# Experts of a hybrid trunk: rows of h gathered as quarter rows by block of 32 tokens and turned in 32x32 blocks on VectorE instead of 128x128 on TensorE

## The chip, the cores and the metric

One core of a Trainium2 chip runs the whole program, two consecutive layers of a decoder trunk. The metric is the device time of one execution in microseconds, less is better; the time before is the median of three runs.

The core's engines run side by side, each with its own list of instructions, and wait for each other through semaphores. TensorE (PE) multiplies, and can turn a tile by multiplying it with the identity; its results go to PSUM. VectorE (DVE) and ScalarE (ACT) work elementwise, VectorE can also turn blocks of 32x32. GpSimd (POOL) builds index tables and issues indirect DMAs (gathers and scatters by row), SyncE (SP) issues the plain DMAs. Sixteen DMA engines move all data between HBM and the SBUF.

## The reference, cut to what matters

```
x = x + mixer(rms_norm(x))                  # layer 0: attention and SSD heads; layer 1: convolution module
h = rms_norm(x) * g                         # 1024 tokens x 1024, float32
group = argmax(h @ w_group + b_group)       # 1 of 4 groups
e1, e2 = top 2 of the group's 8 experts     # of 32 in all
for each token and each of its 2 experts e: # gate_up: 1024 x 1024, down: 512 x 1024
    y += gate * (silu(gu[:, :512]) * gu[:, 512:]) @ w_down[e],   gu = h @ w_gate_up[e]
x = x + y
```

That makes 2048 token slots per layer, 64 for an expert on average, and 6 MB of weights for each of 32 experts in each of two layers.

## The kernel before, in words

The program runs mixer, moe(0), the convolution module (conformer) and moe(1), one after the other. Only moe and the two places that write rows of h for it are touched.

*Rows of h.* ScalarE scales each tile of x (128 tokens) by the inverse root of its mean square and stores the rows in HBM (h_rows). It writes the channels of a row in turned order, channel p * 8 + k at column k * 128 + p (turned_row, L186), because TensorE needs channels on partitions in the order in which the weights are loaded. The last tiles of the mixer and the convolution module do this in tile_rows (L621 and L2044), the last two tiles in moe (L1275).

*Router and tables (L1413 to L1625).* TensorE computes the logits, VectorE the choice of experts, the rank of each token in its expert, and a table: for each expert and each rank, the token. Experts are processed in an order by load: three fixed ones first (FIXED), then sorted ones. Each place in the order has a capacity of 64, 96 or 128 tokens; 84 blocks of 32 tokens (TB) in all per layer. Tokens beyond it go to a path at the end (over). row_index makes from the table the rows to gather: first for the three fixed experts (product SPREAD, so that gathers can start early), then, when the others are sorted, for all (TOTALS). A second table (RANKS, L1442) spread over four groups of 32 partitions gives the rows to scatter (yidx). sort_weights (L1642) writes the order of the experts; SyncE waits for it (order_ready, L1209) before it loads the weights of the fourth expert. count_overflow, place_overflow and index_overflow follow; the last one sets over_ready, for which SyncE waits before it loads the third down matrix (L1217). Weights of the first three experts (gate_up) and the first two (down) are loaded before that.

*Expert loop (L1487).* For expert q:
1. GpSimd has gathered 128 rows of h into one of three buffers (gather, L1348), 4 KB per row; rows without a token are skipped.
2. TensorE turns them, eight products of 128x128 with the identity, into PSUM (turn_tokens, L1445). VectorE multiplies by the gain and writes xT (xT_evacuate, L1627).
3. TensorE runs gate_up for each block of 32 tokens: the 32 columns of xT are the stationary operand, four of them side by side in four groups of 32 columns, each with a quarter of the weights (L1468).
4. ScalarE takes silu, VectorE the product with the up half and turns it in 32x32 blocks (hidden, L1634).
5. TensorE runs down (L1483); four groups of 32 partitions hold the four quarters of a row of y, so that ScalarE's copy (L1288) and GpSimd's scatter (L1356) work on quarter rows of 256 columns.

On TensorE the order is: gate_up of the blocks of q, turn of the rows of q + 1, down of the blocks of q. The rows of q + 4 are gathered when those of q + 1 are turned. SyncE loads gate_up into four buffers and down into three, each as soon as TensorE has finished with the expert that used the buffer (gu_done, d_done).

At the end of layer 1 the rows of y are loaded back, weighted and added to x (L1721); layer 0's are added at the start of the convolution module.

## Time and profile before

| | us |
|---|---|
| median of 3 runs | 2039.64 (2038.15 to 2040.13) |
| span of the profiled execution | 2039.7 |
| TensorE busy | 1861.9 (91%) |
| VectorE busy | 883.6 (43%) |
| ScalarE busy | 427.2 (21%) |
| GpSimd busy | 405.6 (20%) |
| expert loop of layer 1, first gate_up to last scatter issued | 1504.0 to 1999.3 |

The profile shows one execution; its own time is known by its span, from the first to the last instruction. Busy time is the union of an engine's instructions; time in which an engine waits for a semaphore is idle. In the chain of waits, each piece released the next one; "issue" is time in which the engine waited for nothing that the records name (a wait for weights that have long been asked for can look so). The DMA share is the mean busy share of the sixteen DMA engines; values just over 1 come from packets that begin in one stretch and end in the next.

### The profile page before, as it was taken

To read this page: it belongs to the slowest core of one execution; us is meant where nothing else is said; L and a number is where in the kernel's file an instruction comes from. 1 tells how busy PE (TensorE), PEld (TensorE's weight loads), DVE (VectorE), ACT (ScalarE), POOL (GpSimd) and SP (SyncE) were. 2 spreads that over 40 slices of the span, in tenths; PEclk is the share of its full clock that TensorE was granted. 3 is DMA by queue.
4 is the path that set the end of the run, shared out by engine and by line. 5 is a ranking of instruction groups with operands and counts; after the bars stand their busy time and mean duration, and the time that the engine had idled before them with its cause. 6 is when DMAs were issued, how large, how long until landed. Compare 5 with 4: busy or idle time off the path is not lost. (4 is left out here: it accounts for less than half of the span.)

```text
span 2039.7 us, 46987 instructions
## 1 busy us (share of the span) xinstructions
PE 1861.9 (91%) x20566; PEld 1141.8 (56%) x20566; DVE 883.6 (43%) x1980; ACT 427.2 (21%) x965; POOL 405.6 (20%) x524
## 2 busy tenths in 40 slices
PE   7999999999699999988959999799869999999891
PEld 5677766665466666555645444345546666655551
DVE  3666666564811211111135999893271121121114
ACT  2433332345011111110123122233401111111010
POOL 2211111012122222222122011120112222212120
PEclk9999999999699999999979999899979999999996
DMA  9300000044699999999987446413589999999997
GB/s 324 81 11 1 11 10 10 0 186 168 267 426 426 427 424 427 425 425 427 421 310 195 92 103 134 108 32 134 206 332 422 425 425 426 424 426 428 425 405 276
DMA packets 94256, 541.95 MB, mean 266 GB/s; under 512 B 23366, under 2 KB 46970, under 8 KB 76392
## 3 DMA queue, kind: packets, MB, share of 16 engines
q1 hardware_dynamic: 68376, 479.13, 57.3%
q0 software_dynamic: 23040, 51.43, 9.1%
q10 hardware_dynamic: 2640, 8.44, 1.0%
q8 instruction: 160, 2.62, 0.5%
q14 instruction: 40, 0.33, 0.1%
HBM read 504.29 MB, written 43.03 MB: 268 GB/s over the span
## 5 line engine op out<-in xcount | busy, mean ns | idle before, releaser
L1636 DVE TENSOR_TENSOR acts<-acts,ps 128x128 f32<-128x128 f32 x168 | 66.1, 393 | 781.3 <-ACT acts L1294 780.9
L1356 POOL DMA_INDIRECT y_rows<-rows_in_out,yidx x168 | 166.7, 992 | 747.3 <-ACT rows_in_out L1288 720.5
L1468 PE MATMUL ps<-wgu,xT 128*32 128x256 f32 x5376 | 297.7, 381 | 9.8 <-issue 9.7
L1468 PEld LDWEIGHTS ps<-wgu,xT 128*32 128x32 f32 x5376 | 181.7, 110 | 120.9 <-issue 13.1
L1483 PE MATMUL ps<-wd,acts 128*32 128x256 f32 x3520 | 198.6, 380 | 0.0
L1468 PE MATMUL ps<-x_res,xT 128*32 128x256 f32 x2816 | 159.2, 387 | 16.6 <-issue 16.6
L1294 ACT ACTIVATE acts<-ps 128x128 f32<-128x128 f32 x168 | 46.6, 277 | 608.0 <-PE ps L1468 608.0
L1468 PE MATMUL ps<-early_gu,xT 128*32 128x256 f32 x2560 | 146.7, 389 | 7.9 <-DVE xT L1629 4.1
L1483 PEld LDWEIGHTS ps<-wd,acts 128*32 128x32 f32 x3520 | 110.9, 110 | 74.8 <-issue 6.7
L1468 PEld LDWEIGHTS ps<-x_res,xT 128*32 128x32 f32 x2816 | 96.3, 112 | 77.6 <-issue 22.5
L2232 DVE SCALAR_TENSOR_TENSOR conv<-dd,par,conv 128x256 f32<-128x256 f32 (+1 forms) x255 | 131.4, 589 | 0.2
L1288 ACT ACTIVATE rows_in_out<-ps 128x256 f32<-128x256 f32 x168 | 64.4, 384 | 304.5 <-PE ps L1483 304.5
L1468 PEld LDWEIGHTS ps<-early_gu,xT 128*32 128x32 f32 x2560 | 85.0, 113 | 66.9 <-issue 10.1
L865 PEld LDWEIGHTS ps<-m_hT,early_gu 128*128 128x128 f32 x1024 | 116.1, 192 | 4.7 <-issue 3.3
L865 PE MATMUL ps<-m_hT,early_gu 128*128 128x128 f32 x1024 | 116.9, 275 | 0.7 <-DMA early_gu<-in_w_in 0.7
L1859 PE MATMUL ps<-c_hT,early_wd 128*128 128x512 f32 x256 | 114.4, 600 | 3.4 <-ACT sig L2020 3.2
L1895 PE MATMUL ps<-w_pw,c_hT 128*128 128x512 f32 x256 | 114.4, 602 | 1.5 <-ACT c_hT L2037 1.5
L1867 PE MATMUL ps<-c_hT,early_wd 128*128 128x512 f32 x256 | 112.5, 592 | 0.0
L1483 PE MATMUL ps<-early_wd,acts 128*32 128x256 f32 x1856 | 104.7, 380 | 0.0
L919 PE MATMUL ps<-w_out_sb,m_yT 128*128 128x512 f32 x192 | 86.3, 602 | 0.0
L1859 PEld LDWEIGHTS ps<-c_hT,early_wd 128*128 128x128 f32 x256 | 49.0, 192 | 65.4 <-issue 65.0
L1867 PEld LDWEIGHTS ps<-c_hT,early_wd 128*128 128x128 f32 x256 | 48.7, 190 | 61.2 <-issue 61.2
(354 smaller groups left out, 2225.1 us busy)
## 6 DMA issues: line engine op xcount, KB each, us to landing
wgu<-in_moe_w_gate_up SPq DMA_DIRECT2D x32, 4096.0 KB, 30.8
wd<-in_moe_w_down SPq DMA_DIRECT2D x42, 2048.0 KB, 30.4
early_gu<-in_moe_w_gate_up SPq DMA_DIRECT2D x18, 4096.0 KB, 30.7
x_res<-in_moe_w_gate_up SPq DMA_DIRECT2D x14, 4096.0 KB, 28.8
early_wd<-in_moe_w_down SPq DMA_DIRECT2D x22, 2048.0 KB, 26.4
early_wd<-in_conv_w_pw SPq DMA_DIRECT2D x22, 512.0 KB, 5.5
conv<-prod POOLq DMA_DIRECT2D x20, 512.0 KB, 4.5
x_res<-x_park SPq DMA_DIRECT2D x2, 4096.0 KB, 45.9
```

What stands on the lines that cost most here:

```text
L865: mm = pe.matmul(ps[:, bank, (t % 4) * P:(t % 4 + 1) * P], w_x[:, j, t * P:(t + 1) * P], hT[:, j, :], start=(j == 0), stop=(j == KD - 1))
L919: mm = pe.matmul(ps[:, bank, :], attn_T[p][:, j, :] if j < 4 else yT[:, j, :], w_out[:, j, 512 * half:512 * half + 512], start=(j == 0), s ...
L1288: act.activation(y[:, n % YB, :], ps[:, Y + n % 2, 0:D // 4], ACT.Copy).then_inc(y_ready, 1)
L1294: act.activation(sg[:, n % 2, :], ps[:, GU + n % 2, 0:P], ACT.Silu).then_inc(silu_ready, 1)
L1356: pool.indirect_dma_start(out=y_quarters, out_offset=bass.IndirectOffsetOnAxis(ap=yidx[:, tl, q:q + 1], axis=0), in_=y[:, n % YB, :], in_o ...
L1468: mm = pe.matmul(ps[TB * g:TB * g + TB, GU + n % 2, 0:2 * P].rearrange("p (a f) -> p a f", a=2), xT[:, q % 2, j, TB * tl:TB * tl + TB], wg ...
L1483: mm = pe.matmul(ps[TB * g:TB * g + TB, Y + n % 2, 0:D // 4], hhT[:, n % 4, TB * j:TB * j + TB], wd[q % 3][:, j, D // 4 * g:D // 4 * g + D ...
L1636: tt(hh[:, n % 2, :].rearrange("q (k f) -> q k f", k=KF), by_k(sg[:, n % 2, :]), by_k(ps[:, GU + n % 2, P:2 * P]), ALU.mult).then_inc(hh_r ...
L1859: mm = pe.matmul(ps[:, GATE, :], wg[:, p, j, :], hT[:, j, HALF * h:HALF * h + HALF], start=(j == 0), stop=(j == KD - 1))
L1867: mm = pe.matmul(ps[:, LIN + n % 2, :], wa[:, p, j, :], hT[:, j, HALF * h:HALF * h + HALF], start=(j == 0), stop=(j == KD - 1))
L1895: mm = pe.matmul(ps[:, BACK + half, :], yT[:, j, :], w_pw2[:, j, 512 * half:512 * half + 512], start=(j == 0), stop=(j == CT - 1))
L2232: ins = dve.scalar_tensor_tensor(out=out[s], in0=dd[:, s, q + k0:q + k1], scalar=par[:, c, 2 * q - 1 + s:2 * q + s], in1=out[s] if r else ...
```

## The change

Rows of h are gathered per block of 32 tokens instead of per expert. A gather takes 128 quarter rows of 1 KB: partition 32 g + t receives quarter g of the row of token t. So that a turn of 32x32 blocks yields channels on partitions, ScalarE now writes the row in another order: channel (g * 32 + l) * 8 + k at column g * 256 + k * 32 + l. VectorE turns the block (transpose of 128x256 in 32x32 blocks) straight into xT and then multiplies xT by the gain in place (prepare). TensorE turns no rows of h for the experts any more.

There are eight gather buffers of a quarter of the former width, and eight blocks of xT. prepare(n) waits for its gather and for gate_up(n - 8). Before sort_weights VectorE prepares three blocks, after it two more, and in the loop prepare(n + 5) stands behind hidden(n). GpSimd gathers eight blocks at first, then four as the buffers come free, and in the loop gather(n + 12) stands behind scatter(n).

The index tables change with it: the rows to gather are computed from the table that is spread over four groups of partitions, so SPREAD becomes four products, TOTALS goes, and one copy of the table (128x512) takes the place of three. A memset of a gather buffer goes. The path for overflow keeps whole rows and TensorE's turn, behind a copy that puts the columns in the former order.

```diff
-XB, YB = 3, 6
+XB, YB = 8, 6
+QD = D // 4
+PREPARED = 5
 def turned_row(ap):
-    return ap.rearrange("q (p k) -> q k p", k=KD)
+    return ap.rearrange("q (g l k) -> q g k l", g=4, k=KD)
+def stored_row(ap):
+    return ap.rearrange("q (g k l) -> q g k l", g=4, k=KD)
...
 # ScalarE, tile_rows in the mixer (alike in moe and the convolution module)
-act.activation(staged[:, D * i:D * i + D].rearrange("q (k p) -> q k p", k=KD), turned_row(x[:, i, :]), ACT.Copy, scale=k.m_rstd[:, i:i + 1])
+act.activation(stored_row(staged[:, D * i:D * i + D]), turned_row(x[:, i, :]), ACT.Copy, scale=k.m_rstd[:, i:i + 1])
...
 # GpSimd
-            pool.memset(xg[:, XB - 1, :], 0.0).then_inc(zeroed, 1)
-            link(pool.iota(iota_i[:], [[TB // 2, 2], [TB, P // TB], [1, TB // 2]], base=0, channel_multiplier=0))
+            def gather(n):
+                q, tl = blocks_of[n]
+                pool.indirect_dma_start(out=xg[:, n % XB, :], out_offset=None, in_=h_quarters,
+                                        in_offset=bass.IndirectOffsetOnAxis(ap=hidx[:, tl, q:q + 1], axis=0), ...)
...
-            for q in range(XB):
-                gather(q)
+            for n in range(XB):
+                gather(n)
             pool.wait_ge(y_index, 1)
+            def gather_next(n):
+                if n < NB:
+                    pool.wait_ge(xg_turned, n - XB + 1)
+                    pool.wait_ge(gathered[n % XB], 16 * (n // XB))
+                    gather(n)
+            for n in range(XB, XB + PREPARED - 1):
+                gather_next(n)
+            for n in range(NB):
+                scatter(n)
+                gather_next(n + XB + PREPARED - 1)
...
 # TensorE
-            pe.matmul(ps[:, SPREAD, 0:FIXED], tabT[:], fold[:, 0:FIXED], start=True, stop=True).then_inc(spread, 1)
-            pe.wait_ge(tab_ready, 3)
+            for b in range(P // TB):
+                mm = pe.matmul(ps[:, SPREAD, b * FIXED:(b + 1) * FIXED], tabT_rows[:, b, :], fold[:, 0:FIXED], start=True, stop=True)
+            mm.then_inc(spread, 1)
             pe.wait_ge(fold_ready, 1)
-            pe.matmul(ps[:, TOTALS, 0:NE], tabT[:], fold_sorted[:], start=True, stop=True).then_inc(spread, 1)
...
             def gate_up(n):
+                pe.wait_ge(xT_ready, n + 1)
-                    pe.wait_ge(xT_ready, 2 * q + 2)
-                                       xT[:, q % 2, j, TB * tl:TB * tl + TB],
+                                       xT[:, n % XB, j, :],
...
-            turn_expert(0)
             for q in range(NE):
                 for n in range(first_of[q], last_of[q] + 1):
                     gate_up(n)
-                if q + 1 < NE:
-                    turn_expert(q + 1)
                 for n in range(first_of[q], last_of[q] + 1):
                     down(n)
...
 # VectorE, tables
-            dve.tensor_copy(tabT[:], ps[:, TABLE, 0:P]).then_inc(tab_ready, 1)
+            dve.tensor_copy(tabT_rows[:].rearrange("p b (g t) -> p b g t", g=4),
+                            ps[:, TABLE, 0:P].rearrange("p (b t) -> p b t", t=TB).unsqueeze(2).to_broadcast([P, P // TB, 4, TB])).then_inc(tab_ready, 1)
...
             dve.wait_ge(spread, 1)
-            row_index(ps[:, SPREAD, 0:FIXED], 0, FIXED)
+            row_index(ps[:, SPREAD, 0:P // TB * FIXED], 0, 0, FIXED)
-            for half in range(2):
-                dve.tensor_copy(tabT_rows[...], ...).then_inc(tab_ready, 1)
...
+            link(tt(cmp[:], cmp[:], eid[:, :].unsqueeze(1).to_broadcast([P, NE, NE]), ALU.mult))
             dve.wait_ge(spread, 2)
-            row_index(ps[:, TOTALS, FIXED:NE], FIXED, NE)
-            link(tt(cmp[:], cmp[:], eid[:, :].unsqueeze(1).to_broadcast([P, NE, NE]), ALU.mult))
-            dve.wait_ge(spread, 3)
-            link(ts(empty_y[:], rows, 0.0, float(PAD), ALU.is_equal, ALU.mult))
-            link(stt(out=yf[:], in0=rows, scalar=4.0, in1=empty_y[:], op0=ALU.mult, op1=ALU.add))
+            dve.wait_ge(h_index, 1)
+            row_index(ps[:, RANKS, 0:P // TB * NE], 0, FIXED, NE)
             ts(yidx[:], yf[:], quarter[:, 0:1], None, ALU.add).then_inc(y_index, 1)
...
 # VectorE, experts
+            def prepare(n):
+                dve.wait_ge(gathered[n % XB], 16 * (n // XB + 1))
+                if n >= XB:
+                    dve.wait_ge(gu_done, n - XB + 1)
+                dve.transpose(xT[:, n % XB, :, :].rearrange("p k t -> p (k t)"), xg[:, n % XB, :]).then_inc(xg_turned, 1)
+                dve.wait_ge(xg_turned, n + 1)
+                tt(xT[:, n % XB, :, :], xT[:, n % XB, :, :], g_exp[:, :].unsqueeze(2).to_broadcast([P, KD, TB]), ALU.mult).then_inc(xT_ready, 1)
...
+            for n in range(CAP[0] // TB):
+                prepare(n)
             sort_weights()
-            dve.wait_ge(turned, 1)
-            xT_evacuate(0, CAP[0], xT_ready)
+            for n in range(CAP[0] // TB, PREPARED):
+                prepare(n)
             count_overflow()
             place_overflow()
             for n in range(NB):
                 hidden(n)
-                if n == last_of[q] and q + 1 < NE:
-                    dve.wait_ge(turned, q + 2)
-                    xT_evacuate((q + 1) % 2, CAP[q + 1], xT_ready)
+                if n + PREPARED < NB:
+                    prepare(n + PREPARED)
                 if n == 0:
                     index_overflow()
```

## Rows read from the trace of the kernel before

**Rows 1.** The page, parts 2 and 3: slices of 51 us, and a queue.

```profile
PE   7999999999699999988959999799869999999891
...
GB/s 324 81 11 1 11 10 10 0 186 168 267 426 426 427 424 427 425 425 427 421 310 195 92 103 134 108 32 134 206 332 422 425 425 426 424 426 428 425 405 276
...
q0 software_dynamic: 23040, 51.43, 9.1%
```

**Rows 2.** Windows of 10 us: busy us by engine (count), clock, DMA share, GB/s.

```profile
1490.00:1500.00 10.00, 4.88 (x45) 3.95 (x45) 9.29 (x29) 0.00 (x0) 3.95 (x3) 0.50 0.40 148
...
1560.00:1570.00 10.00, 10.00 (x180) 6.08 (x176) 2.82 (x8) 1.04 (x4) 0.00 (x0) 1.00 0.99 408
...
1850.00:1860.00 10.00, 6.14 (x86) 3.65 (x80) 0.00 (x0) 0.77 (x2) 3.04 (x3) 0.83 1.03 435
```

**Rows 3.** Chain of waits, layer 1: start us, us, what.

```profile
1503.03 0.94 DVE xT L1629 x2
1504.01 12.69 PE ps L1468 x192
1516.70 1.02 PE ps L1450 x8
...
1820.79 2.74 issue
...
1984.02 2.46 issue
```

**Rows 4.** Timeline of SyncE's DMA issues, layer 0, then layer 1.

```profile
546.23 0.36 SPq L1182 DMA_DIRECT2D x_res<-in_moe_w_gate_up  x1
557.10 0.33 SPq L1185 DMA_DIRECT2D wd<-in_moe_w_down  x1
...
1503.88 0.34 SPq L1182 DMA_DIRECT2D x_res<-in_moe_w_gate_up  x1
1514.93 0.33 SPq L1185 DMA_DIRECT2D wd<-in_moe_w_down  x1
```

**Rows 5.** Timeline of all engines before layer 1's loop.

```profile
1492.34 0.29 DVE L1587 COPY wd<-ps 128x128 f32<-128x128 f32 x1
...
1494.06 0.16 DVE L1595 TENSOR_TENSOR hidx<-wd 128x3 int32<-128x3 f32 x1
1494.14 0.74 DVE L1600 COPY rows_in_out<-ps 128x256 f32<-128x256 f32 x2
...
1495.12 1.21 POOL L1349 DMA_INDIRECT rows_in_out<-h_rows,hidx  x1 [11.60 <-DVE hidx L1595]
...
1498.26 1.90 PE L1442 MATMUL ps<-wd,rows_in_out 128*128 128x32 f32 x8
...
1501.60 1.21 DVE L1643 TENSOR_REDUCE wd<-wd 128x32 f32<-128x1024 f32 x1
```

**Rows 6.** Groups by form: count, busy us, mean ns; a product from the timeline.

```profile
L1640 DVE STREAM_TRANSPOSE acts<-acts 128x128 f32<-128x128 f32 x168 | 52.3, 311 | 5.8
...
L1629 DVE TENSOR_TENSOR xT<-ps,g_exp 128x384 f32<-128x384 f32 x64 | 32.7, 552 | 0.0
...
L1629 DVE TENSOR_TENSOR xT<-ps,g_exp 128x256 f32<-128x256 f32 x56 | 21.2, 419 | 0.0
...
1486.80 0.62 DVE L1575 TENSOR_TENSOR wd<-wd 128x256 f32<-128x256 f32 x1
```

**Rows 7.** DMA queues in 1560:1820, in 1496:1503 with landing, landing over the span.

```profile
q1 hardware_dynamic: 4651, 100.35, 90.2%
q0 software_dynamic: 4631, 9.51, 9.6%
...
q0 software_dynamic: 432, 0.91, 44.2%
...
rows_in_out<-h_rows,hidx POOLq DMA_INDIRECT x4, 4.0
...
rows_in_out<-h_rows,hidx POOLq DMA_INDIRECT x64, 21.1
```

More of the change, by code:

```diff
@@ L1126, in moe @@
         V = part_of(acts, 0, [P, 2 * NT, NE])
-        R = xT[:, :, :, :].rearrange("p b k t -> p (b k) t")
-        tabT = early([P, P])
+        xT_flat = xT[:, :, :, :].rearrange("p b k t -> p (b k t)")
+        x_early = [xT_flat[:, KD * P * n:KD * P * n + KD * P].rearrange("p (k t) -> p k t", k=KD) for n in range(2)]
+        R = xT_flat.rearrange("p (n t) -> p n t", t=P)
         tabT_rows = part_of(y_spare, 0, [P, P // TB, P])
         fold = behind[2]
-        wrap, hf = early([P, NE]), early([P, NE])
-        empty_y, yf = part_of(acts, 512, [P, P // TB, NE]), part_of(acts, 640, [P, P // TB, NE])
+        empty_y, yf, wrap = part_of(acts, 512, [P, P // TB, NE]), part_of(acts, 640, [P, P // TB, NE]), part_of(acts, 768, [P, P // TB, NE])
         order_f = early([P, NE])
@@ L1415, in route @@
                 for j in range(KD):
[L1416 removed]
+                    mm = pe.matmul(ps[:, LOGITS, i * NR:(i + 1) * NR], x_early[i % 2][:, j, :], w_router[:, j, :], start=(j == 0), stop=(j == KD - 1))
                 mm.then_inc(routed, 1)
@@ L1496, in over @@
             def over(j):
-                pe.wait_ge(o_gathered, j * 16 + 16)
-                turn_tokens(0, o_turned, by_rank=False)
+                pe.wait_ge(o_ordered, j + 1)
+                for i in range(KD):
+                    mm = pe.transpose(ps[:, TRN + i // 4, (i % 4) * P:(i % 4 + 1) * P], over_by_k[:, i * P:(i + 1) * P], ident[:])
+                mm.then_inc(o_turned, 1)
                 pe.wait_ge(o_xT, j * 2 + 2)
@@ L1709, in over @@
                 tt(over_ih[:], over_slot[:], over_h[:], ALU.add).then_inc(o_index, 1)
+                dve.wait_ge(o_gathered, j * 16 + 16)
+                dve.tensor_copy(over_by_k.rearrange("q (k g l) -> q g k l", k=KD, g=4), stored_row(over_x)).then_inc(o_ordered, 1)
                 dve.wait_ge(o_turned, j + 1)
-                xT_evacuate(0, P, o_xT)
+                for half in range(2):
+                    tt(over_xT[:, 4 * half:4 * half + 4, :], ps[:, TRN + half, :].rearrange("p (k t) -> p k t", k=4),
+                       g_exp[:, 4 * half:4 * half + 4].unsqueeze(2).to_broadcast([P, 4, P]), ALU.mult).then_inc(o_xT, 1)
                 dve.wait_ge(o_silu, j + 1)
```

98 lines of the change are left out of this document (35 added, 63 removed).

## The prediction

> **What bounds the kernel now.** I read the page first: its parts 2 and 3 [rows 1] show the span of 2039.7 us with two long plateaus of 424 to 428 GB/s, slices 11 to 19 and 30 to 38, one for the experts of each layer. The change lies in these stretches. TensorE is busy there as well, 9 tenths and more in most slices, so the page alone leaves open which of the two sets the end.
>
> The windows of 10 us settle it [rows 2]. From 1490 to 1500 the 16 DMA engines are busy 0.40 of the time, and the weights that were asked for early have arrived; in 1560:1570, early in the expert loop, their share is 0.99 while TensorE is busy all the time; in 1850:1860 it is 1.03 while TensorE is busy for 6.14 of 10 us. So the DMA engines are full from the start of the loop, and TensorE falls behind them only for as long as three experts' weights, loaded ahead, last.
>
> The chain [rows 3] shows the same from the other side. Work on TensorE follows without a hole from 1504 to 1820, with eight turns of rows (L1450) of 1.02 us before each expert but the first. Then come five holes named "issue", from 2.74 us at 1820 to 2.46 us at 1984 ahead of the last expert, 15 us together; there gate_up has its rows and its PSUM and waits for nothing but its weights. Layer 0 has the same plateau.
>
> So what sets the end of a layer is the weight stream: when it starts, and how long it runs. Its start is in SyncE's issues [rows 4]. The load of the fourth gate_up matrix waits for the sorted order of the experts (issued at 1503.88; the order is ready at 1503.03, where the chain of [rows 3] goes on to the evacuation L1629), the load of a down matrix behind it waits for over_ready (1514.93). Layer 0 has the same two at 546.23 and 557.10. A gate_up matrix is 4096 KB, 9.9 us at 425 GB/s: the first load ends near 1513.8, and the second comes 1.1 us late already. From there on the share stays at 1, so whatever delays that second load delays the end of the layer.
>
> **The change, part by part.**
>
> *TensorE's turns.* 31 of 32 experts in a layer have eight turns of 1.02 us on the chain [rows 3]: 31.6 us of TensorE's time per layer go. In the plateau this buys nothing: TensorE reaches the next gate_up earlier and waits for the same weights. Its holes grow from 15 us to some 50 us per layer (15 + 31.6 + the later stream below - 2.6 that it loses at the start, also below). I take 0. If the stream gave way it would be worth 63 us in both layers; that is a rival.
>
> *Preparing blocks on VectorE.* For each of 84 blocks of a layer VectorE turns 128x256 and multiplies by the gain. STREAM_TRANSPOSE of 128x128 takes 311 ns, and the evacuations show what 128 columns more cost on this engine: 552 - 419 = 133 ns [rows 6]. So 128x256 is an estimate of 0.44 us; it can't be under 0.31 nor over twice that, 0.62. The Trainium skill, page "Vector Engine (DVE) Microarchitecture Reference", section 3.8, says that the transpose is pipelined to sustain one element per cycle per lane. No row shows that; by it the 133 ns hold, and by a transpose that doubled with its width the sum below would be 2.1 us higher. The product: 0.42 us, as the evacuation of 128x256; the dearest 128x256 product of the trace takes 0.62 [rows 6]. With two gaps of 0.03 us between linked steps a block costs 0.93 us, ends 0.73 and 1.30. Against it the evacuations of L1629 go (0.94 us for the first expert [rows 3]). Over the loop VectorE gains 84 x 0.93 less 32 x 0.9, some 50 us per layer; it is busy 2 to 3 of 10 us there, and that is hidden. A prepare stands five blocks ahead of its use and behind hidden(n) in VectorE's order, so a late gather would hold up hidden(n+1); the gathers are issued twelve blocks ahead, more than 30 us, and a gather lands in 21.1 us at the median [rows 7]. Nothing for that.
>
> *The stretch before the loop* is not hidden, because it carries order_ready and over_ready. Step by step, in layer 1 [rows 5]:
> - The copy of the table at 1492.34 becomes one of 128x512: the two copies of L1600 took 0.74 us together, I take 0.69, until 1493.03. SPREAD then needs four products instead of one. Eight passes of this kind (L1442) took 1.90 us at half clock (0.50 in [rows 2]), so they end at 1494.95; 0.4 us later (an estimate, from how VectorE follows PE in this stretch) VectorE makes four short ops of 0.16 us. The first indices are ready near 1496.0 instead of 1494.22.
> - The two copies of L1600 go, so what followed at 1494.88 now follows at 1496.0: +1.1. One row_index (29 columns) and the three ops of L1623 to L1625 become one row_index and one op, some 0.3 us less, and the product of L1620 merely moves ahead of the wait. VectorE reaches the point where it sorted the weights (1501.60) at about 1502.4 or 1502.5: +0.9. Ends +0.3 (the products of SPREAD run in full behind L1588) and +1.8 (the full delay of the first indices stays).
> - There, three blocks are now prepared before sort_weights: 3 x 0.93 = 2.8 us. Their gathers: POOL issues the first 0.9 us after the indices, as before, at 1496.9, the next ones some 1.4 us apart (1.21 for the issue and a gap), and they land 4.0 us after the issue in this quiet stretch [rows 7]; the third is there at 1503.7, its turn comes at 1504.3. No wait; if they came a microsecond later, +0.7.
> - So order_ready moves by 0.9 + 2.8 = +3.7 us. From there to the load at 1514.93 it was 11.9 us of VectorE's work (counting, placing and indexing the overflow, hidden(0)). Out of it goes the evacuation (0.94), into it go prepare(3), (4) and (5): +1.85. That load moves by 5.5 us per layer; the first one ends at 1517.5 and DMA stands idle for some 3 us instead of 1.1.
>
> TensorE starts 0.5 us earlier, but its third block waits for hidden(0), which stands behind all this: 2 to 3 us lost at the start, made up within three experts, as the stream is late too.
>
> *The gathers.* 84 gathers of 128 quarter rows (1 KB) take the place of 32 of 128 rows (4 KB); only valid rows move, so the bytes stay, 8.4 MB per layer. Quarter rows share packets: 168 scatters of 128 quarter rows and 64 gathers of 128 rows would be 29,696 packets, and the software queue has 23,040 [rows 1]. In a full stretch this queue, gathers and scatters together, takes 9.6% of 16 x 260 us for 9.51 MB, 42 us of one engine per MB, and the weights 90.2% for 100.35 MB, 37.4 [rows 7]. Gathers alone, in the quiet stretch, took 44.2% of 16 x 7 us for 0.91 MB, 54. So the new gathers cost the stream between -2.4 us and +6.5 us per layer more than now (8.4 MB x (37.4 - 42) or (54.4 - 42), over 16 engines). I take 0, since scatters of this very size are half of the 42. GpSimd issues 52 more DMAs per layer at 1.21 us [rows 5], some 60 us of the 500; it waits for y most of the time, and its longer work is hidden by that.
>
> *Rows of h in the new order.* ScalarE writes as many elements as before; four of layer 1's tiles go in two halves, which adds a fixed cost of an instruction to each, while TensorE has the last products of the convolution module to do. The removed memset and iota run beside TensorE's turns. 0.
>
> **Sum.** 2 layers x 5.5 us = 11 us on the profiled span of 2039.7; the span stands 0.1 us from the median of the runs, 2039.64 (2038.15 to 2040.13), so nothing is added for that: 2050.8. Ends of VectorE's part: 0.3 + 6 x 0.73 - 0.94 = 3.7 and 1.8 + 6 x 1.30 - 0.94 = 8.7 per layer, so 2047 to 2057; with the gathers' ends 2042 to 2070.
>
> **Rivals.**
> - *TensorE sets the pace after all.* The loads wait for buffers that TensorE frees (SyncE issues them one by one behind gu_done and d_done), so that a faster TensorE makes a faster stream. For it: TensorE is busy all through 1504 to 1820. Against it: a DMA share of 0.99 there, and loads land some 30 us after issue, so several stand in the queue. It would decide if the share could rise by more than 1% to 2%. 2039.7 - 63 + 5 for the start: 1982. Half of that, if the first half of each layer counted: about 2015. Chance of some such gain 11%.
> - *The gathers give the delay back.* The first twelve gathers run in the longer quiet stretch, and from then on the software queue has fewer packets for skipped rows: at -2.4 us per layer and cheap prepares (3.7), 2 x 1.3: 2042, hardly over the time before. Chance 7%.
> - *Small gathers load the stream.* At 54 us per MB, 2050.8 + 13 = 2064. For it: the share is already 1, so every engine-microsecond counts. Against it: scatters of 1 KB rows are in the 42. Chance 9%. The Trainium skill, page "DMA: Bandwidth & Descriptors", section "Bandwidth", calls transfers under 64 KB descriptor-dominated and lists 32% of peak at 64 KB, 78% at 1 MB. By that rule a 128 KB gather would be far dearer than a whole-row one; the full stretch does not bear it out, as many small DMAs overlap there with the weights.
>
> **How the numbers follow.** The forecast, a stream that starts 4 to 9 us late per layer, has 73%; with the rivals 11%, 7% and 9%. Predicted: 2050.8. Its own range is 2046 to 2058; eight in ten over all cases: 2043 to 2061, which leaves out the fast rival and the far end of the dear gathers. This kernel's time can be told from another at about 0.2%, 4 us: faster 0.11; same 0.08 (the give-back case and a little of the low end); slower 0.81.
>
> **What would show it.** No L1450 on TensorE, and holes before gate_up of about 50 us per layer instead of 15; the DMA share still 1 in the plateau. The issue of the fourth gate_up matrix some 4 us, of the down matrix behind it some 5.5 us later after the router than now, with a hole in the DMA share of about 3 us between. STREAM_TRANSPOSE of 128x256 at 0.44 us, products at 0.42. The last gate_up of each layer later by what the second load is. The prediction is wrong if the share falls below 0.97 in the loop while TensorE runs without holes, if the plateau's GB/s change, or if order_ready does not move.

## The result

The changed kernel takes 2053.9 us, median of 4 runs (2051.3 to 2055.7), against 2039.6 of the kernel before (4 runs on the same chip, 2038.2 to 2040.1): 1.0074 times, 95% interval 1.006 to 1.0088, 14.3 us slower. The profiled executions have spans, from first to last instruction, of 2053.9 and 2039.7 us. The device time of an execution is some 1.8 us more than its span (2055.7 us for the profiled one of the changed kernel), so that the spans agree with the medians only by chance; below, spans are compared with spans.

**The page after**, parts 2 and 3, slices of 51 us [rows 1]:

```profile
PE   7999999999599989788959999699869998979892
...
GB/s 322 80 11 1 11 10 10 0 185 193 230 422 424 422 422 424 423 424 422 424 297 203 93 107 132 107 32 133 219 292 424 424 420 427 421 423 423 424 411 280
...
q0 software_dynamic: 21888, 51.45, 9.0%
```

TensorE has a seven or an eight in four plateau slices that had nines, and most slices of the plateaus stand at 422 to 424 GB/s instead of 424 to 427. The software queue moves the same bytes in fewer packets (21,888 against 23,040).

**SyncE's issues after**, layer 0, then layer 1 [rows 4]:

```profile
549.57 0.36 SPq L1193 DMA_DIRECT2D x_res<-in_moe_w_gate_up  x1
562.08 0.33 SPq L1196 DMA_DIRECT2D wd<-in_moe_w_down  x1
...
1515.31 0.34 SPq L1193 DMA_DIRECT2D x_res<-in_moe_w_gate_up  x1
1528.06 0.33 SPq L1196 DMA_DIRECT2D wd<-in_moe_w_down  x1
1529.15 0.34 SPq L1193 DMA_DIRECT2D early_gu<-in_moe_w_gate_up  x1
```

In what follows a layer's clock starts where SyncE parks x, ahead of all that the change touches: at 427.87 and 1383.40 us in the kernel before, at 428.17 and 1391.85 after. By it, the fourth gate_up matrix (gu(3) in the expectations) goes out at 118.4 and 120.5 us before, at 121.4 and 123.5 after: 3.0 us later in either layer. The third down matrix (wd(2)) goes from 129.2 and 131.5 to 133.9 and 136.2: 4.7 us later in either layer. The fifth gate_up matrix (gu(4)), which needs the buffer of expert 0, follows 1.1 us behind it; TensorE has left that buffer by then (it starts the down products of expert 0 at 1526.92 us), so in the changed kernel it only comes behind wd(2) in SyncE's order.

**Timeline of VectorE and TensorE after**, before and at the start of layer 1's loop [rows 3, 5]; in square brackets how long the engine stood idle, and for what:

```profile
1503.51 0.17 DVE L1588 TENSOR_SCALAR acts<-ps 128x12 f32<-128x12 f32 x1 [1.09 <-PE ps L1448]
...
1510.57 0.44 DVE L1621 STREAM_TRANSPOSE xT<-rows_in_out 128x256 f32<-128x256 f32 x1
1511.04 0.43 DVE L1623 TENSOR_TENSOR xT<-xT,g_exp 128x256 f32<-128x256 f32 x1
...
1514.29 0.18 DVE L1637 CAST order<-wd 128x32 int32<-128x32 f32 x1
...
1522.95 0.38 DVE L1629 TENSOR_TENSOR acts<-acts,ps 128x128 f32<-128x128 f32 x1
...
1523.47 3.66 PE L1464 MATMUL ps<-early_gu,xT 128*32 128x256 f32 x64 [2.84 <-DVE acts L1629]
```

VectorE waits 1.09 us for the eight passes of SPREAD, prepares the first blocks from 1510.57 on, has the order of the experts at 1514.47, and gets to hidden(0) at 1522.95; TensorE waits 2.84 us for that before its third block.

**Groups by form after** (count, busy us, mean ns) [rows 6]:

```profile
L1623 DVE TENSOR_TENSOR xT<-xT,g_exp 128x256 f32<-128x256 f32 x168 | 71.5, 426 | 5.8
...
L1621 DVE STREAM_TRANSPOSE xT<-rows_in_out 128x256 f32<-128x256 f32 x168 | 68.0, 405 | 0.1
```

**What TensorE waited for** between 1500 and 2010 us after (total us, times, longest); "issue" is the wait for weights:

```profile
PE ps L1464 <- issue: 32.5, 8, 5.6
PE ps L1479 <- issue: 8.9, 3, 3.7
...
PE ps L1464 <- DVE acts L1629: 2.8, 1, 2.8
```

The first two make 41.4 us of holes, against the 15 us of [rows 3].

**Where the time went: two windows per layer.** The first runs from 110 to 150 us on the layer's clock, where the stream of weights starts again; the second from about 400 to 560, well inside the plateau. Columns as in [rows 2]: busy time of PE, PEld, DVE, ACT, POOL (count), clock, DMA share, GB/s. Before:

```profile
537.87:577.87 40.00, 35.81 (x554) 22.14 (x558) 24.15 (x72) 2.84 (x10) 8.41 (x8) 0.86 0.86 338
827.00:987.00 160.00, 146.19 (x2512) 90.31 (x2507) 26.40 (x71) 16.52 (x50) 35.21 (x35) 0.98 1.01 426
1493.40:1533.40 40.00, 33.46 (x507) 20.42 (x508) 24.53 (x79) 2.54 (x8) 9.03 (x8) 0.81 0.79 312
1783.00:1943.00 160.00, 147.49 (x2525) 93.34 (x2521) 26.59 (x71) 16.79 (x51) 35.59 (x36) 0.98 1.01 426
```

After:

```profile
538.17:578.17 40.00, 31.64 (x516) 19.17 (x520) 29.66 (x90) 2.81 (x9) 20.61 (x18) 0.86 0.74 289
828.00:988.00 160.00, 134.03 (x2303) 84.56 (x2296) 36.43 (x100) 15.47 (x47) 45.85 (x46) 0.91 1.01 423
1501.85:1541.85 40.00, 30.89 (x480) 19.23 (x483) 30.00 (x91) 2.54 (x8) 19.40 (x18) 0.83 0.68 267
1791.00:1951.00 160.00, 135.37 (x2292) 82.47 (x2288) 35.37 (x97) 15.36 (x47) 47.50 (x47) 0.90 1.01 424
```

In the first window the share falls from 0.86 to 0.74 and from 0.79 to 0.68. Times 40 us, the DMA engines stand idle for 10.4 and 12.8 us instead of 5.6 and 8.4: 4.8 and 4.4 us more, 9.2 in both layers. In the second window they are as full as before, but move 423 and 424 GB/s instead of 426. A layer streams from about 150 to 560 us of its clock; if the rate of the second window holds for all of it, that is 410 x (1 - 423.5/426) = 2.4 us per layer, 4.8 in both (read over the whole 410 us, the rate is 423 instead of 426 in either layer, which would make 2.9). The two sums make 14.0 of the 14.2 us between the spans; they are good to about 1 us. VectorE has 36 us of work in the second window instead of 26 and TensorE 134 instead of 146; neither ends a layer.

The last expert's gate_up shows the end of the stream directly. Before, layer 0 and layer 1:

```profile
1027.53 7.11 PE L1468 MATMUL ps<-early_gu,xT 128*32 128x256 f32 x128 [1.41 <-issue]
1986.48 8.65 PE L1468 MATMUL ps<-early_gu,xT 128*32 128x256 f32 x128 [2.46 <-issue]
```

After:

```profile
1035.88 9.69 PE L1464 MATMUL ps<-early_gu,xT 128*32 128x256 f32 x128 [4.58 <-issue]
2001.35 9.94 PE L1464 MATMUL ps<-early_gu,xT 128*32 128x256 f32 x128 [4.52 <-issue]
```

By the layer's clock it starts 8.1 and 6.4 us later, 14.5 in both. It also takes 2.6 and 1.3 us longer: behind its longer hole TensorE runs it at a granted clock of 0.72 and 0.70 (1 is 2.4 GHz, 0.5 is 1.2) instead of 1.00 and 0.82. From the last down product on, what follows is 2.5 and 2.0 us shorter (to the next layer's clock, and to the end), so the two nearly cancel in the total. Why it is shorter was not explored.

### The profile page after: what moved, and what is told of

Same layout as the page of the kernel before. It is cut to its first block and busy times, and to the rows that moved or that the text cites. A ratio compares the mean times of both kernels' runs of the same rounds, so it can differ in the third digit from the quotient of the medians.

```text
span 2053.9 us, 46566 instructions
## 1 busy us (share of the span) xinstructions
PE 1815.9 (88%) x20062; PEld 1132.8 (55%) x20062; DVE 953.5 (46%) x2180; ACT 428.2 (21%) x969; POOL 513.9 (25%) x624
## 3 DMA queue, kind: packets, MB, share of 16 engines
q0 software_dynamic: 21888, 51.45, 9.0%
## 5 line engine op out<-in xcount | busy, mean ns | idle before, releaser
L1464 PE MATMUL ps<-wgu,xT 128*32 128x256 f32 x5376 | 304.3, 386 | 26.5 <-issue 26.5
L1464 PEld LDWEIGHTS ps<-wgu,xT 128*32 128x32 f32 x5376 | 189.8, 112 | 136.3 <-issue 37.4
L1479 PE MATMUL ps<-wd,acts 128*32 128x256 f32 x3520 | 204.1, 387 | 17.1 <-issue 15.1
L1464 PE MATMUL ps<-x_res,xT 128*32 128x256 f32 x2816 | 168.0, 402 | 30.4 <-issue 30.4
L1359 POOL DMA_INDIRECT rows_in_out<-h_rows,hidx x168 | 175.1, 1042 | 75.9 <-issue 50.2
L1479 PEld LDWEIGHTS ps<-wd,acts 128*32 128x32 f32 x3520 | 126.5, 112 | 87.8 <-issue 22.8
L1464 PE MATMUL ps<-early_gu,xT 128*32 128x256 f32 x2560 | 151.5, 397 | 20.3 <-issue 9.3
L1464 PEld LDWEIGHTS ps<-x_res,xT 128*32 128x32 f32 x2816 | 104.9, 116 | 91.9 <-issue 45.6
L1464 PEld LDWEIGHTS ps<-early_gu,xT 128*32 128x32 f32 x2560 | 92.7, 115 | 75.9 <-issue 26.3
L1479 PEld LDWEIGHTS ps<-early_wd,acts 128*32 128x32 f32 x1856 | 63.5, 110 | 42.0 <-issue 3.6
```

The costliest lines, as they stand in the source:

```text
L1359: pool.indirect_dma_start(out=xg[:, n % XB, :], out_offset=None, in_=h_quarters, in_offset=bass.IndirectOffsetOnAxis(ap=hidx[:, tl, q:q + ...
L1464: mm = pe.matmul(ps[TB * g:TB * g + TB, GU + n % 2, 0:2 * P].rearrange("p (a f) -> p a f", a=2), xT[:, n % XB, j, :], wgu[gu_of[q]][:, j, ...
L1479: mm = pe.matmul(ps[TB * g:TB * g + TB, Y + n % 2, 0:D // 4], hhT[:, n % 4, TB * j:TB * j + TB], wd[q % 3][:, j, D // 4 * g:D // 4 * g + D ...
```

## The experiments

The theory is that of the prediction: the stream of weights sets a layer's end, and it starts late. The runs were to show which issue starts it, whether the late start is the whole loss, and what lowers the rate. All times are medians of 5 runs unless said otherwise, beside runs of the kernel before on the same chip (medians of 2039.0 to 2040.6). Runs of one kernel spread over 2 to 6 us, so a difference of 2 us between two medians is not told from none.

**e1: the order of the experts first.**

```diff
+            sort_weights()
-            for n in range(CAP[0] // TB):
+            for n in range(PREPARED):
                 prepare(n)
-            sort_weights()
-            for n in range(CAP[0] // TB, PREPARED):
-                prepare(n)
             count_overflow()
```

> The changed kernel with one move on VectorE: sort_weights (a 1.2 us sum and the cast to order) stands ahead of the first three prepares, not behind them. The third gate_up load (gu(3), SP, waits for order) should go out about 3 x 0.85 = 2.6 us earlier in each layer; the third down load (wd(2), waits for over_ready) at the same time as now. Theory (the weight stream is unbroken from wd(2) on, so the issue of wd(2) sets the end of a layer): no change against the changed kernel, 2054 +- 1.5, about +14 against before. Rival A (the order of the experts starts the stream, gu(3) sets the end): 2 x 2.6 = 5 us less, 2049. Rival B (TensorE's pace sets the end, VectorE's start does not): no change either, so this run tells the theory from A only.

2053.1 us, 1.007 times before (1.0056 to 1.0083). SyncE's issues in layer 1 (the layer's clock starts at 1389.73):

```profile
1509.81 0.34 SPq L1193 DMA_DIRECT2D x_res<-in_moe_w_gate_up  x1
1525.00 0.33 SPq L1196 DMA_DIRECT2D wd<-in_moe_w_down  x1
```

gu(3) went out at 120.1 instead of 123.5 us, wd(2) at 135.3 instead of 136.2, and the time is that of the changed kernel within 1 us. The order of the experts is not what starts the stream. gu(3), 4096 KB, takes 9.9 us at 425 GB/s, and then there is little to read until wd(2): from 1521 to 1525 us the DMA share is 0.36.

**e2: the overflow first.**

```diff
-            for n in range(CAP[0] // TB):
-                prepare(n)
             sort_weights()
-            for n in range(CAP[0] // TB, PREPARED):
+            for n in range(2):
                 prepare(n)
             count_overflow()
             place_overflow()
+            index_overflow()
             for n in range(NB):
...
                 hidden(n)
-                if n + PREPARED < NB:
-                    prepare(n + PREPARED)
-                if n == 0:
-                    index_overflow()
+                for m in range(2 if n == 0 else n + PREPARED, min(n + PREPARED + 1, NB)):
+                    prepare(m)
```

> The changed kernel with VectorE's start in another order: sort_weights, two prepares, count_overflow, place_overflow and index_overflow, then hidden(0), then the other prepares of the first five; one prepare is done after each hidden as before. Ahead of over_ready there are then two prepares instead of five, and no hidden(0) with its wait of 2.8 us: wd(2) should go out about 3.5 us earlier in each layer than in the changed kernel. Theory (issue of wd(2) sets the end of each layer): 2 x 3.5 = 7 us less, about 2047. Rival A (gu(3) sets it): 2 x 2.6 = 5 us less, 2049, and the same gain in the run that only moves the sort. Rival B (TensorE's pace, the gathers, or the rate of the stream set it): no change, 2054.

2052.2 us, 1.0062 times before (1.0048 to 1.0075): 1.6 us less than the changed kernel's median, not 7. The profiled execution, 2050.5 us, is 3.4 us shorter than that of the changed kernel, and its first windows have 19.2 us of idle DMA instead of 23.2, so something was gained, but about half of what was expected. SyncE's issues in layer 1 (clock from 1388.89):

```profile
1509.89 0.34 SPq L1193 DMA_DIRECT2D x_res<-in_moe_w_gate_up  x1
1521.30 0.33 SPq L1196 DMA_DIRECT2D wd<-in_moe_w_down  x1
1528.50 0.34 SPq L1193 DMA_DIRECT2D early_gu<-in_moe_w_gate_up  x1
```

TensorE there:

```profile
1522.93 5.35 PE L1464 MATMUL ps<-early_gu,xT 128*32 128x256 f32 x64 [4.03 <-DVE xT L1623]
```

wd(2) did go out 3.8 us earlier, at 132.4 us, nearly where the kernel before has it. But gu(4) now comes at 139.6, 2.3 us later than in the changed kernel: it needs the buffer of expert 0, whose third block had to wait for prepare(2), which I had put behind the overflow and hidden(0). wd(2), 2048 KB, keeps the stream busy for 4.9 us, until 137.3; then it stands for 2.3. So the theory in its first form was too simple: the stream runs on only if wd(2) is out 9.9 us after gu(3), and gu(4) 4.9 us after wd(2); each that is late adds a hole.

**e3: TensorE's turns put back as idle work.**

```diff
+                if q + 1 < NE:
+                    for j in range(KD):
+                        pe.transpose(ps[:, TRN + j // 4, (j % 4) * P:(j % 4 + 1) * P], ident[:], ident[:])
                 for n in range(first_of[q], last_of[q] + 1):
                     down(n)
```

> The changed kernel with TensorE's turns put back as work without a purpose: 8 transposes of 128x128 (of the identity, into the same places of PSUM) between the gate_ups and the downs of each expert, 31 times in a layer, results unused. TensorE gets back about 31 x 0.7 to 1.0 = 22 to 31 us of work in each layer. Theory (the stream sets the end, TensorE only follows it): within 1.5 us of the changed kernel, or up to 3 us less if the filled holes keep TensorE at its higher clock when it comes to the last experts. Rival B (TensorE sets the pace somewhere): 20 to 60 us more, 2075 to 2115.

2056.3 us, 1.008 times before (1.0066 to 1.0094), 2.4 us more than the changed kernel's median; neither 20 us more nor up to 3 less, and not told from no change. The mean granted clock went back from 0.941 to 0.955 (0.957 before), and the last gate_up took 7.1 us in both layers, at a granted clock of 1.00. The last product of a layer ended 0.4 and 2.8 us earlier by the layer's clock than in the changed kernel, but what follows it took 2.3 and 3.6 us longer. So the cold stretches of TensorE cost nothing that could be had back. The 63 us of turns that the change takes from TensorE (31.6 per layer) are worth at most these 2.4 us, of which the share in the first window, 0.70 and 0.69, 24.4 us idle in both layers against 23.2, shows 1.2. The rate in the second window stays at 423 GB/s.

**b2: the kernel before with nothing but a delay.**

```diff
+            for _ in range(11):
+                link(tt(W[:], E[:], E[:], ALU.mult))
             sort_weights()
```

> The kernel before with nothing but a delay on VectorE: 11 products of 128x256 (0.43 us each, 4.7 us, results unused) ahead of sort_weights in each layer. order_ready, over_ready, and with them the issues of gu(3) and wd(2), come about 4.7 us later; gathers, turns and everything in the loops are as before. Theory (the late issue of wd(2) is the main part of the loss): 2 x 4.7 = 9.4 us more, about 2049, of the 14 that the change costs; what is left, some 5 us, is the stream's lower rate and the tails. If the delay made the whole loss: 2054. Rival (the loss comes from what the change does in the loops, quarter-row gathers and VectorE's turns): 2040 to 2041.

2050.3 us, 1.0046 times before (1.0032 to 1.0059): 10.3 us of the 14.3. Windows as above (layer 0, layer 1):

```profile
537.80:577.80 40.00, 30.77 (x458) 18.96 (x462) 26.50 (x78) 2.54 (x8) 8.41 (x8) 0.77 0.74 287
827.00:987.00 160.00, 147.42 (x2512) 90.73 (x2505) 26.27 (x70) 16.64 (x51) 35.99 (x36) 0.96 1.01 426
1500.22:1540.22 40.00, 29.30 (x442) 18.15 (x446) 27.73 (x83) 2.26 (x7) 9.17 (x8) 0.77 0.71 270
1790.00:1950.00 160.00, 147.12 (x2520) 93.14 (x2515) 26.26 (x70) 17.03 (x52) 36.36 (x36) 0.98 1.01 426
```

The first windows have 10.4 and 11.6 us of idle DMA, 8.0 more than before, and the plateau keeps its 426 GB/s. A delay on VectorE ahead of the loop (its eleven products took 5.0 us in layer 1; wd(2) went out 5.0 and 4.2 us later), with TensorE's turns and whole-row gathers as they were, costs most of what the change costs. What is left is the rate.

**e6: both loads early.** The four operations of count_overflow that need no order stand ahead of the wait for SPREAD, and:

```diff
-            for n in range(CAP[0] // TB):
+            for n in range(2):
                 prepare(n)
             sort_weights()
-            for n in range(CAP[0] // TB, PREPARED):
-                prepare(n)
             count_overflow()
             place_overflow()
             for n in range(NB):
...
                 hidden(n)
-                if n + PREPARED < NB:
-                    prepare(n + PREPARED)
                 if n == 0:
+                    prepare(2)
                     index_overflow()
+                for m in range(3 if n == 0 else n + PREPARED, min(n + PREPARED + 1, NB)):
+                    prepare(m)
```

> The changed kernel with VectorE's start ordered for both loads that restart the stream: the four operations of count_overflow that need no order stand in the wait for SPREAD; then prepare 0 and 1, sort_weights, the rest of count_overflow, place_overflow, hidden(0), prepare 2, index_overflow, the other prepares. Where only the overflow was brought forward, wd(2) went out 3.7 us earlier in each layer but gu(4), which waits for the third gate_up of expert 0, went out 2.0 us later, and the time hardly moved. Here both should be earlier: DVE saves 1.0 us of wait, two prepares and 2.8 us of waiting for hidden(0); wd(2) about 3.3 us and gu(4) about 3 us earlier per layer than in the changed kernel. Theory (the stream restarts when both wd(2) and gu(4) are out, and a layer ends as much earlier): 2 x 3 = 6 us less than the changed kernel, about 2047; the rest up to 2040 is the stream's lower rate, some 2 us per layer, and the tails. Rival B (the gathers or VectorE's work in the loop set the loss): 2052 to 2054.

2049.6 us, 1.0048 times before (1.0034 to 1.0062): 4.2 us less than the changed kernel's median, where 6 were expected; the two intervals (1.006 to 1.0088 there) just touch. SyncE's issues in layer 1 (clock from 1389.17):

```profile
1511.82 0.34 SPq L1193 DMA_DIRECT2D x_res<-in_moe_w_gate_up  x1
1522.09 0.33 SPq L1196 DMA_DIRECT2D wd<-in_moe_w_down  x1
1523.17 0.34 SPq L1193 DMA_DIRECT2D early_gu<-in_moe_w_gate_up  x1
```

wd(2) is at 132.9 and gu(4) at 134.0 us, each 3.3 us earlier than in the changed kernel and 1.4 and 0.5 later than in the one before. The first windows have shares of 0.78 and 0.73, 19.6 us idle, 5.6 more than before; with 4.8 for the rate that makes 10.4, and 10.1 were measured between the medians. (In layer 0 parking x took 70.4 us here instead of 68.9; its window is taken 1.5 us later for that. Where it stands by the clock the share is 0.74, and the spans differ by 11.0.) So the order of VectorE's work gives back some 30% of the loss. Part of the idle time that stays is not the late loads: in layer 1 the software queue has moved 0.86 MB from 110 us of the layer's clock to the issue of wd(2), against 1.16 MB in the kernel before; gathers now wait for blocks to be prepared. These 0.3 MB fall into the full stream, where [rows 7] have 42 us of one engine per MB: 0.8 us. That was not tested by itself.

**e4 and e5: what lowers the rate.** e4 leaves out VectorE's part of prepare from block 12 on, e5 the gathers.

```diff
 # e4
+                if n >= 12:
+                    dve.sem_inc(xg_turned, 1)
+                    dve.sem_inc(xT_ready, 1)
+                    return
                 dve.transpose(xT[:, n % XB, :, :].rearrange("p k t -> p (k t)"), xg[:, n % XB, :]).then_inc(xg_turned, 1)
 # e5
-                if n < NB:
+                if n < 12:
                     pool.wait_ge(xg_turned, n - XB + 1)
...
-                dve.wait_ge(gathered[n % XB], 16 * (n // XB + 1))
+                if n < 12:
+                    dve.wait_ge(gathered[n % XB], 16 * (n // XB + 1))
```

> The changed kernel without VectorE's part of prepare from block 12 on (no STREAM_TRANSPOSE, no product with g_exp; the blocks' xT stays that of earlier blocks, so the later blocks' results are of other rows); the gathers and all else stay. Read is the rate of DMA in the full stretch, 425.6 GB/s before and 422.3 to 422.9 in the changed kernel. If VectorE's two more passes over SBUF in each block slow the transfers: back to about 425.5, and 2 us less per layer, about 2050. If it is the gathers of quarter rows: still 422 to 423, 2054.

> The changed kernel without the gathers from block 12 on (VectorE turns what earlier gathers left in xg, so the later blocks' results are of other rows); VectorE's work and all else stay. The stream has some 9 MB less to share with in each layer (of 9.5 MB that the queue of gathers and scatters moves in the full stretch of 260 us, about half are gathers), so by 425 GB/s a layer should end 13 to 20 us earlier: 2015 to 2028. Read is the rate of DMA: if the gathers of quarter rows cause the lower rate, back to about 425.5 GB/s and the weights' packets to 616 ns each of 16 KB; if VectorE's work does, still 422 to 423.

The times, 2137.9 and 2089.1 us (2 runs each), can't be used: with other rows in layer 0, layer 1 sends tokens to the path for overflow. In layer 0 only what is named differs. Its second window in e4, and then in e5:

```profile
827.00:987.00 160.00, 135.40 (x2300) 80.98 (x2296) 17.60 (x50) 15.40 (x47) 47.38 (x47) 0.90 1.01 423
```

```profile
826.00:986.00 160.00, 145.81 (x2548) 94.45 (x2544) 37.92 (x104) 17.18 (x52) 25.54 (x26) 0.94 1.01 427
```

Without VectorE's passes (17.6 us busy instead of 36.4) the rate is still 423 GB/s; without the gathers it is 427. By the layer's own clock layer 0 of e5 ends (first product of the convolution module) at 607.6 us instead of 629.8, 22 us less where 13 to 20 were expected. VectorE's work does not carry the lower rate. The gathers are left, but a kernel without any has fewer bytes to move as well, so e5 does not tell whether their form does it.

**e7: quarter rows in the kernel before.**

```diff
             def gather(q):
...
+                for g in range(4):
+                    pool.indirect_dma_start(out=xg[:, q % XB, D // 4 * g:D // 4 * g + D // 4], out_offset=None, in_=h_quarters,
+                                            in_offset=bass.IndirectOffsetOnAxis(ap=hidx4[:, g, q:q + 1], axis=0),
+                                            bounds_check=last_quarter, oob_is_err=False).then_inc(gathered[q % XB], 16)
...
                 dve.sem_inc(over_ready, 1)
+                dve.wait_ge(h_index, 2)
+                for g in range(4):
+                    ts(hidx4[:, g, FIXED:NE], hidx[:, FIXED:NE], 4.0, float(g), ALU.mult, ALU.add).then_inc(h_index, 1)
```

> The kernel before with only the form of its later gathers changed: from the fourth expert on each gather of 128 whole rows (4 KB each) is four gathers of quarter rows (1 KB each) with indices 4 x row + g, made by four small operations behind over_ready; TensorE still turns, and the order ahead of wd(2) and gu(4) is that of before. Theory (quarter rows in the stream lower its rate): 425.4 GB/s falls to about 423 in the full stretch, 16 KB packets of weights take about 621 ns instead of 616, and a layer is about 2 us longer: 2043 to 2046 with the fourth gather going out some 12 us later, in the stream instead of ahead of it. Rival (the rate fell for another reason: the deeper queue of loads, TensorE's holes, or the order of loads): 425.4 GB/s stays, 2040 to 2041.

2089.3 us, 1.0241 times before (1.0227 to 1.0255), far off either expectation. Its chain of waits in layer 1 has what the loops of the kernels before and after don't have in theirs, scatters of y (start us, us, what):

```profile
1625.97 35.64 DMA y_rows<-rows_in_out,yidx
...
1673.98 43.99 DMA y_rows<-rows_in_out,yidx
...
1824.46 27.62 DMA y_rows<-rows_in_out,yidx
...
1880.90 40.78 DMA y_rows<-rows_in_out,yidx
...
1949.85 44.86 DMA y_rows<-rows_in_out,yidx
```

With four gathers in a row for each expert, GpSimd's queue gets to the scatters late and a scatter takes up to 45 us until it has landed; ScalarE waits for its y buffers (17 times, 113.5 us in all between 1500 and 2010 us), TensorE behind it. That is a cost of this experiment alone: in the changed kernel a gather stands between two scatters, and its scatters land in 16.5 us at the median between 1560 and 1820 us, against 21.8 in the kernel before. Where the stall is over, in the second window, the rate can be read:

```profile
827.00:987.00 160.00, 147.89 (x2496) 86.84 (x2492) 25.43 (x70) 15.87 (x50) 66.21 (x67) 0.96 1.01 424
1804.00:1964.00 160.00, 146.97 (x2484) 86.37 (x2480) 25.35 (x70) 15.75 (x50) 65.69 (x65) 0.96 1.01 424
```

424 GB/s with TensorE's turns, whole-expert buffers and VectorE's loop work of before: the rate of the changed kernel. In this window every kernel here with whole-row gathers (before, b2, b5) has 426 in both layers, and every one with quarter rows (the changed kernel, e1, e2, e3, e6, e7) has 423 or 424. Nor is it the depth of the queue of loads: between 1560 and 1820 us those into wgu land 19.6 us after their issue in e7, 31.6 in the kernel before, 45.4 in the changed one. So in the second window quarter rows lower the rate from 426 to 424. What in them does it is open: in the changed kernel they make fewer packets on that queue, not more.

**b5: the kernel before, its chain put first.** If the three issues set the start, the kernel before should gain as well.

```diff
-            dve.wait_ge(spread, 3)
-            rows = ps[:, RANKS, 0:P // TB * NE].rearrange("p (b e) -> p b e", e=NE)
-            link(ts(empty_y[:], rows, 0.0, float(PAD), ALU.is_equal, ALU.mult))
-            link(stt(out=yf[:], in0=rows, scalar=4.0, in1=empty_y[:], op0=ALU.mult, op1=ALU.add))
-            ts(yidx[:], yf[:], quarter[:, 0:1], None, ALU.add).then_inc(y_index, 1)
...
             sort_weights()
             dve.wait_ge(turned, 1)
             xT_evacuate(0, CAP[0], xT_ready)
             count_overflow()
             place_overflow()
+            index_overflow()
+            dve.wait_ge(spread, 3)
+            rows = ps[:, RANKS, 0:P // TB * NE].rearrange("p (b e) -> p b e", e=NE)
+            link(ts(empty_y[:], rows, 0.0, float(PAD), ALU.is_equal, ALU.mult))
+            link(stt(out=yf[:], in0=rows, scalar=4.0, in1=empty_y[:], op0=ALU.mult, op1=ALU.add))
+            ts(yidx[:], yf[:], quarter[:, 0:1], None, ALU.add).then_inc(y_index, 1)
             for n in range(NB):
                 hidden(n)
...
-                if n == 0:
-                    index_overflow()
```

> The kernel before (TensorE turns) with two moves in VectorE's order, no operation added or taken: index_overflow stands ahead of hidden(0), and the three operations that make yidx (0.85 us, needed first by the first scatter) stand behind index_overflow instead of ahead of sort_weights. gu(3) should go out 0.85 us earlier and be done 9.9 us later, wd(2) about 1.5 us earlier (0.85, and hidden(0) 0.7), gu(4) about 1.6 us later, which wd(2)'s 4.9 us of transfer cover. Theory (the stream restarts by gu(3), 9.9 us later by wd(2), 4.9 us later by gu(4), whichever is late): DMA stands idle 1.1 us less per layer, 2037 to 2038.5. Rival B (TensorE's late third gate_up costs the layer): 2040 to 2043. Rival C (neither matters): 2039.6 to 2040.6.

2040.9 us (11 runs) beside 2039.0 (15 runs), 1.0006 times (0.9997 to 1.0015): no gain, and the expectation of 2037 to 2038.5 fell. Windows of layer 1: 110 to 150 us, and 160 to 240 us of its clock (from 1383.13):

```profile
1493.13:1533.13 40.00, 32.91 (x458) 19.42 (x462) 23.46 (x73) 2.54 (x8) 9.02 (x8) 0.78 0.82 318
1543.00:1623.00 80.00, 80.00 (x1422) 48.44 (x1418) 14.52 (x39) 9.16 (x28) 19.33 (x20) 1.00 1.00 417
```

The kernel before, 160 to 240 us of its clock:

```profile
1543.00:1623.00 80.00, 80.00 (x1420) 48.38 (x1412) 14.91 (x40) 9.14 (x28) 18.16 (x18) 1.00 1.01 425
```

In layer 1 gu(3) went from 120.5 to 118.8 and wd(2) from 131.5 to 129.4, but gu(4) went from 133.5 to 136.3, 2 us past the end of wd(2), which was expected to cover it. By these three issues the stream gained only 0.1 us (1.7 and 0.4 won, 2.0 lost), so that this run does not test the theory. The share in the first window is 0.82 instead of 0.79, 1.2 us less of idle DMA. But right behind it the full stream moves 417 GB/s instead of 425, which costs 80 x (1 - 417/425) = 1.5 us and takes the gain back. Layer 0 has 0.86 in the first window, as before, and 420 GB/s behind it. Why is not explored; in the second window of this kernel the rate is 426 again. So quarter rows are not the only thing that lowers the rate early in a stream. No version was found that beats the kernel before.

## Why the prediction was right, and where it was not

Predicted were 2050.8 us (2043 to 2061) and slower with 0.81; measured 2053.9. The mechanism was right; one term was mis-sized, and another error of the opposite sign hid part of it. Step by step:

- *What bounds a layer.* Right. b2 makes a layer longer by a delay on VectorE alone, and e3 gives TensorE 63 us of work back for 2.4 us. The chain of waits names TensorE for most of the loop before and after; the DMA share and the issues told more.
- *TensorE's turns buy nothing.* Right: the holes grew from 15 to 41 us in layer 1 (50 forecast). The rival that TensorE sets the pace is out.
- *Cost of a prepare.* 0.44 + 0.42 forecast; 405 ns in the mean for the transpose of 128x256, 426 for the product, 0.82 us per block by the starts in the timeline (three in 2.47 us) instead of 0.93.
- *The stretch before the loop.* +3.7 us for the fourth gate_up matrix and +5.5 for the down matrix behind it; measured +3.0 and +4.7. By the layer's clock the first indices came 1.6 us later (1.8 forecast), the point where the first block is prepared 0.5 us later (118.7 against 118.2; 0.9 forecast), and three prepares took 2.5 us (2.8 forecast).
- *From that to the end.* Forecast: the delay of wd(2), once per layer, 11 us. Measured: 9.2 us of idle DMA, which is 4.7 us late twice. The step was right, and too dear by what the prepares and the tables took less. Its wording holds only while gu(4) is out before wd(2) has been read, as in the changed kernel; in e2 it is not. hidden(0) held up TensorE's third block by 2.84 us, where the prediction said 2 to 3, to be made up; no cost of it is seen, since gu(4) waited behind wd(2) in any case.
- *The gathers cost nothing.* This is the term that was mis-sized. Taken was 0, between -2.4 and +6.5 us per layer; the lower rate makes 2.4. By the prediction's own words, that it is wrong if the plateau's GB/s change, this step failed. That the scatters, half of the queue's 42 us per MB, are quarter rows too was no evidence on what the other half does to the weights. The queue's own share did not rise; what shows it is the GB/s at a full share:

```profile
DMA packets 9143, 109.93 MB, mean 423 GB/s; under 512 B 2567, under 2 KB 2603, under 8 KB 4987
...
q1 hardware_dynamic: 4635, 99.62, 90.1%
q0 software_dynamic: 4467, 9.69, 9.8%
```

In [rows 7] as long a stretch carries 100.35 MB of weights in 90.2% of the engines' time, here 99.62 MB in 90.1%; the software queue has 9.51 MB in 9.6% and 9.69 MB in 9.8%. A busy share at 1 hides such a loss. That quarter rows share packets is right, but the count of 29,696 takes in rows without a token, which are skipped; here 9.69 MB, over 9,400 pieces of 1 KB, went in 4467 packets.
- *Luck.* With the gathers at their 4.8 us and the start as forecast the sum would have been 2055.6, with the start as measured and the gathers at 0 about 2049; the errors of -1.8 and +4.8 us make the 3 us between 2050.8 and 2053.9. The slower last gate_up (2.6 and 1.3 us) stood in no term either; it does not show in the total because what follows it was shorter by 2.5 and 2.0 us. That the span of the profile stood 0.1 us from the median was chance as well, but the forecast is a difference and does not hang on it.
- *The gathers give the delay back* was the rival at 2042. It is out: the stream got slower, not faster.
- *Small gathers load the stream* was the rival at 2064. Its direction is there, at less than half its price: 4.8 us instead of 13. The Trainium skill, page "DMA: Bandwidth & Descriptors", section "Bandwidth", lists 32% of the peak for a transfer of 64 KB and 78% for one of 1 MB. The trace agrees in the direction alone: a gather of 128 KB in place of 512 cost a full stream 0.6%.

## What to carry to other kernels

Where transfers run at a full share to the end of a stage, look for the first moment from which the share stays at 1: what delayed the loads ahead of it made the stage here longer by as much, and the 63 us of work taken from TensorE behind it were worth nothing. List all the loads that restart the stream, with the time that each one covers; advancing one of them can move the hole to the next (e2, b5). And read GB/s beside the share: two kernels with shares of 1.01 differed by 2.5 GB/s, here a third of the loss by the estimate above.

## What the runs showed of the hardware

- STREAM_TRANSPOSE of float32 took 405 ns for 128x256 (168 of them) and 311 ns for 128x128.
- Gathers of 1 KB pieces instead of 4 KB lowered a full stream of 16 DMA engines from 426 to 423 or 424 GB/s, though their queue had fewer packets and the same busy time per MB (9.8% for 9.69 MB, 9.6% for 9.51); without gathers it was 427 (one layer, e5).
- A full stretch ran slower for other reasons too: 417 and 420 GB/s in the first 80 us of b5's streams at shares of 1.00 and 1.01, against 425 in the kernel before at 1.00 and 1.01, with the same instructions in another order.
- The same 128 products of gate_up took 7.1 us at a granted clock of 1.00, 8.7 at 0.82 and 9.7 and 9.9 at 0.72 and 0.70; the engine had stood idle for 1.4, 2.5, 4.6 and 4.5 us before them.
- Four gathers in a row on GpSimd's queue made scatters behind them take up to 45 us to land, against a median of 21.8 before.
